# The centring and the weight of a closing LayerNorm, spread anew over VectorE, ScalarE and GpSimd

**Trace summary.** How to read it: one execution, slowest core, us unless ns; L and a number is a source line. 1 busy time by engine, 2 the same in 40 slices (tenths; PEclk the granted TensorE clock), 3 DMA queues, 4 the chain that set the end, 5 groups by cost and what they waited for, 6 DMA issues and landing times.

```text
span 736.2 us, 13890 instructions; the slowest of 8 cores (720.5 to 736.2 us)
## 1 busy us (share of the span) xinstructions
PE 621.5 (84%) x4180; PEld 307.1 (42%) x4180; DVE 546.6 (74%) x1409; ACT 333.5 (45%) x529; POOL 286.1 (39%) x188
## 2 busy tenths in 40 slices
PE   0145686898799999998999889999999999999973
PEld 0122343343344544454445444444445544444431
DVE  1001175967388898899999749987988998899987
ACT  0040143654344664454447444745644654445531
POOL 4001021452244444444456114543444454455442
PEclk9997698999799999999999989999999999999996
DMA  8999997699473234422735767642342223222322
GB/s 147 190 175 171 175 223 181 169 223 140 98 210 79 76 116 88 80 83 73 229 112 121 264 203 204 183 131 79 107 166 80 80 80 80 80 79 80 101 52 100
DMA packets 67225, 97.67 MB, mean 133 GB/s; under 512 B 43808, under 2 KB 49184, under 8 KB 64576
## 3 DMA queue, kind: packets, MB, share of 16 engines
q1 hardware_dynamic: 60352, 81.58, 41.0%
q0 software_dynamic: 6800, 15.21, 13.6%
HBM read 79.99 MB, written 24.38 MB: 142 GB/s over the span
## 4 chain that ended last, share of the span: by engine, by line
PE 50%; DVE 14%; another core or an unknown queue 10%; DMA 7%; issue 7%; SPq 5%; ACT 5%; DVEq 1%; POOL 0%; ACTq 0%; POOLq 0%
PE ps L309 26%; PE ps L356 10%; PE ps L326 6%; DMA xt<-wout 4%; SPq L1223 2%; DMA mixT<-mixed 2%; PE ps L344 2%; ACT Eb L708 2%; DVE rA L795 2%; DVE Sst L979 2%; DVE sg L810 2%; DVE scr L815 1%; PE ps L382 1%; DVE rc L832 1%
## 5 line engine op out<-in xcount | busy, mean ns | idle before, releaser
L356 PE MATMUL ps<-wog,mixT 128*128 128x512 bf16 x528 | 127.7, 397 | 15.0 <-DMA mixT<-mixed 7.8
L1065 POOL TENSOR_TENSOR qkr<-rA,rB 128x1024 bf16<-128x1024 f32 x33 | 83.1, 2517 | 101.1 <-DVE rB L803 101.1
L1046 POOL TENSOR_TENSOR ot<-ot,lnb_bc 128x1024 f32<-128x1024 f32 x32 | 75.6, 2361 | 94.4 <-ACT ot L675 57.5
L1052 POOL TENSOR_TENSOR scr<-scr,smalls_s 128x1 f32<-128x1 f32 x33 | 44.8, 1356 | 149.9 <-DVE scr L868 147.7
L356 PEld LDWEIGHTS ps<-wog,mixT 128*128 128x128 bf16 x528 | 53.1, 101 | 83.9 <-issue 27.8
L309 PE MATMUL ps<-wsb_vr,hT 128*128 128x512 bf16 x264 | 66.1, 395 | 4.1 <-DMA wsb_vr<-w_vr 4.1
L309 PE MATMUL ps<-wsb_ga,hT 128*128 128x512 bf16 x264 | 64.3, 387 | 3.1 <-DMA wsb_ga<-w_ga 3.1
L309 PE MATMUL ps<-wsb_gr,hT 128*128 128x512 bf16 x264 | 64.0, 386 | 2.6 <-DMA wsb_gr<-w_gr 2.6
L309 PE MATMUL ps<-wsb_kr,hT 128*128 128x512 bf16 x264 | 62.8, 381 | 3.2 <-DMA wsb_kr<-w_kr 3.2
L616 ACT ACTIVATE hT<-xT_s,condT 128x512 bf16<-128x512 f32 x64 | 46.4, 802 | 37.1 <-DVE condT L951 37.1
L309 PE MATMUL ps<-wsb_qr,hT 128*128 128x512 bf16 x264 | 62.7, 380 | 0.0
(11 more groups left out here) (151 smaller groups left out, 1111.3 us busy)
## 6 DMA issues: line engine op xcount, KB each, us to landing
xT_s<-xT SPq DMA_DIRECT2D x8, 2048.0 KB, 9.5
xt<-xp SPq DMA_DIRECT2D x32, 512.0 KB, 4.6
yp<-ot SPq DMA_DIRECT2D x31, 512.0 KB, 2.7
tabt<-tabs SPq DMA_DIRECT2D x33, 128.0 KB, 4.4
wog<-wada POOLq DMA_DIRECT2D x2, 1024.0 KB, 17.9
sld<-wada POOLq DMA_DIRECT2D x2, 1024.0 KB, 44.3
cch<-wada POOLq DMA_DIRECT2D x2, 1024.0 KB, 51.6
sld<-srT SPq DMA_DIRECT2D x8, 256.0 KB, 5.8
```

What stands on the lines that cost most here:

```text
L356: ins = e.matmul(bank(2 + nh), mixT[:, kc, :], wog[:, kc, nh * 512:(nh + 1) * 512], start=kc == 0, stop=kc == 7)
L1046: e.tensor_tensor(o, o, lnb_bc[:], ALU.add).then_inc(p_yout, 1)
L1052: e.tensor_tensor(rsl, vpl, smalls[:, 16:17], ALU.pow).then_inc(p_rsl, 1)
L1065: e.tensor_tensor(qkr[:].rearrange("p h d -> p (h d)"), rA[:], rB[:], ALU.add).then_inc(p_qk, 1)
```

**Starting point.**

- time, median of 3 runs: 743.28 us (731.68 to 746.84)
- span of the profiled execution, slowest core: 736.2 us (the eight cores 720.5 to 736.2)
- TensorE busy: 621.5 us, 84%
- VectorE busy: 546.6 us, 74%
- ScalarE busy: 333.5 us, 45%
- GpSimd busy: 286.1 us, 39%
- centring, L874, VectorE: 32 times, 1276 ns each
- bias, L1046, GpSimd: 32 times, 2361 ns each
- scaling, L675, ScalarE: 32 times
- chain that ended last: PE 50%, DVE 14%, issue 7%, ACT 5%, POOL 0%

**Computes.**

```python
h = x * (1 + scale) + shift              # adaLN, scale/shift/gate = silu(c) @ w_ada + b_ada
z = h @ w_in                             # 1024 -> 3328: q_a k_a v_a g_a q_r k_r v_r g_r
o_a = sliding_window_attention(q_a, k_a, v_a, sinks)          # window 128
o_r, S = retention_chunks(rotary(q_r), rotary(k_r), v_r, S)   # chunks of 128, 4 heads
o_r = group_norm(o_r) * gn_w
y = concat(o_a * silu(g_a), o_r * silu(g_r)) @ w_out
r = alpha * x + gate * y                 # (tokens, 1024), f32
mu = r.mean(-1); var = ((r - mu) ** 2).mean(-1)
out = (r - mu) * rsqrt(var + 1e-5) * ln_w + ln_b
```

**Patch.** The centring leaves VectorE. VectorE now writes the negated mean (`ngm`). ScalarE first multiplies it by 1/sqrt(var) into `shl`, waits for its own result, and scales the row with `shl` as bias, so that it computes (r - mu) * rstd in one pass. The weight `ln_w` is multiplied in by a new GpSimd instruction, ahead of the bias. The last tile's own path keeps its centring.

```diff
@@ semaphores a_shl, p_lnw and two scratch columns are new
+    ngm = scr[:, 76:77]
+    shl = scr[:, 77:78]
@@ ScalarE
         def scale_out(u):
             e.wait_ge(v_lnc, at(u))
             e.wait_ge(p_rsl, at(u))
-            e.activation(out=ot[:, u % 2, :], in_=ot[:, u % 2, :], func=AF.Copy, scale=rsl).then_inc(a_on, 1)
+            e.activation(out=shl, in_=ngm, func=AF.Copy, scale=rsl).then_inc(a_shl, 1)
+            e.wait_ge(a_shl, at(u))
+            e.activation(out=ot[:, u % 2, :], in_=ot[:, u % 2, :], func=AF.Identity, bias=shl, scale=rsl).then_inc(a_on, 1)
@@ VectorE, row_stats
-            if u > 0:
-                e.wait_ge(v_lnc, u)
             after_steps()
             step(e.bn_aggr(mv_ln, st_ln))
             after_steps()
             if u > 0:
                 e.wait_ge(p_rsl, u)
             e.tensor_scalar(vpl, mv_ln[:, 1:2], LN_EPS, None, ALU.add).then_inc(v_vpl, 1)
-
-        def row_centre(u):
-            o = ot[:, u % 2, :]
-            if u == 0:
-                e.wait_ge(d_ln, 32)
-            e.scalar_tensor_tensor(o, o, mv_ln[:, 0:1], lnw_bc[:], ALU.subtract, ALU.mult).then_inc(v_lnc, 1)
+            if u > 0:
+                e.wait_ge(a_shl, u)
+            e.tensor_scalar(ngm, mv_ln[:, 0:1], -1.0, None, ALU.mult).then_inc(v_lnc, 1)
@@ VectorE, in the loop over the tiles (and in the sample tile's own loop)
                     row_stats(u - 1)
-                    row_centre(u - 1)
@@ GpSimd
         def affine_bias(u):
             o = ot[:, u % 2, :]
             e.wait_ge(a_on, at(u))
+            if u == 0:
+                e.wait_ge(d_ln, 32)
+            e.tensor_tensor(o, o, lnw_bc[:], ALU.mult).then_inc(p_lnw, 1)
+            e.wait_ge(p_lnw, at(u))
             e.tensor_tensor(o, o, lnb_bc[:], ALU.add).then_inc(p_yout, 1)
```

More of the change, by code:

```diff
@@ L287, in build_program @@
     (a_ct, a_wo, a_esink, a_hT, a_T, a_kf, a_vf, a_vr, a_va, a_tg, a_Ec, a_Ep, a_Sbf, a_mixR, a_mixT, a_qkrT, a_on,
-     a_En, a_Ecc, a_Sbs, a_oT, a_uT) = sems(
+     a_En, a_Ecc, a_Sbs, a_oT, a_uT, a_shl) = sems(
         "a_ct a_wo a_esink a_hT a_T a_kf a_vf a_vr a_va a_tg a_Ec a_Ep a_Sbf a_mixR a_mixT a_qkrT a_on "
-        "a_En a_Ecc a_Sbs a_oT a_uT")
+        "a_En a_Ecc a_Sbs a_oT a_uT a_shl")
     (v_scT, v_scG, v_cond, v_g0, v_g1, v_gS, v_gnwf, v_hTs, v_P, v_gy0, v_gy, v_lnr, v_Ec, v_Ep, v_S, v_vpe, v_rot, v_gc, v_mixA, v_vpl,
@@ L294, in build_program @@
         "v_sg v_lnc v_En v_Ecc v_Snw v_last v_step")
-    p_ones, p_qk, p_ks, p_rstd, p_rsl, p_vm4, p_yout = sems("p_ones p_qk p_ks p_rstd p_rsl p_vm4 p_yout")
+    p_ones, p_qk, p_ks, p_rstd, p_rsl, p_vm4, p_lnw, p_yout = sems("p_ones p_qk p_ks p_rstd p_rsl p_vm4 p_lnw p_yout")
     def pe_program(e):
@@ L1030, in dve_program @@
                         row_stats(u - 1)
-                    if it == 8:
-                        row_centre(u - 1)
                     if it == 13:
```

**Predicted.** TensorE was taken to bound tiles with extra projection chunks, VectorE the twelve or so without. A 13 us gain less 3.6 and 2 us gave about 7 us, from 743.3 to 736 us, 8 chances in 10 between 724 and 749 us.

**Effect.** New time over old: 0.9888, so faster.

| | before | after |
|---|---|---|
| time, median of 5 runs | 743.28 us (730.91 to 746.84) | 724.19 us (721.63 to 743.21) |
| span of the slowest core, profiled execution | 736.2 us | 720.1 us |
| VectorE busy | 546.6 us | 521.0 us |
| GpSimd busy | 286.1 us | 336.2 us |
| ScalarE busy | 333.5 us | 346.5 us |

The ratio is 0.9888, 95% interval 0.9843 to 0.9933: 1.1% faster, within 2%. On the 730.91 us of the lowest run before, 1.1% is about 8 us.

A forecast was written before the change was run, and what follows sets the result against it.

The forecast's parts named there:

- twelve tiles without a chunk at 1.1 us each: VectorE, tiles without extra projection chunks: centring gone (1.2 us on the path), negated mean back (0.1 us), about 13 us gained.
- GpSimd's root of the row variance: GpSimd L1052: 1.40 us beside the centring, 0.56 us alone; should fall and pay for ScalarE's small extra instruction.
- GpSimd's wait ahead of the sum that completes the rotation: GpSimd, gap from 680.21 to 683.86 us before L1065: swallows most of the added 2.35 us pass and 0.2 us wait.
- 18 chunk tiles 0.2 us each for late transposes: Rotation's sum ends at most some tenths later, ahead of TensorE's transposes; 0.2 us in each of 18 chunk tiles, 3.6 us.
- VectorE's eps addition: VectorE L825 seems to wait for GpSimd's long instruction; the later start can hold it 0.3 us longer.
- The longer pass: End of the program: GpSimd's longer pass can hold the last tile up by about 2 us.
- The strongest way to the other side: Rival: GpSimd's two passes hold VectorE's two-operand SBUF instructions or L1065 0.7 us in 32 tiles, 22 us, giving 752 us.
- 13 less 3.6 less 2: Whole kernel: VectorE's gain less chunk-tile charge less last-tile charge, about 7 us.
- The 736 us: Whole kernel: forecast time, about 7 us below 743.3 us.

**Why the prediction held, and where single steps missed.**

The main cause: VectorE's 1.27 us centring stood on the path wherever VectorE had no idle time, and it is gone. Tiles without an extra projection chunk and without idle time on VectorE fell from 16.63 to 15.59 us. With 1.29 us of other VectorE work (row statistics) put back in the same place of the changed kernel, and nothing else changed, they went back to 16.73 us and the kernel took 743.0 us in one run, against 730.5 to 733.8 us for the kernel before in the same series. Two tiles that ran at a lower granted clock are 8.9 us longer there than before, and the others sum to 4.5 us above before. So the cause is read from the lengths of the tiles, and the whole time agrees with it. The 33 tiles are counted from 0 below.

- **The forecast took twelve tiles without a chunk at 1.1 us each, about 13 us.** The mechanism was right, the size was off. Of eleven such tiles five gave the full 1.04 us, three gave 0.69, two gave 0.4 to 0.6, and tile 18 gave nothing. Four tiles with one chunk, which were forecast to give nothing, gave 0.36 us each. All these together are 9.7 us. In the 0.69 us tiles TensorE took over as the limit: when ScalarE's extra step for the bias was left out of the changed kernel, VectorE was 0.39 us quicker there, and then waited 0.40 us for TensorE's output projection.
- **GpSimd's root of the row variance was to fall from 1.40 us towards 0.56 us, once no centring runs beside it.** It did, from 44.8 to 20.5 us in all. It was no source of the gain: with VectorE's time put back and the root still at 0.56 us the gain was gone.
- **GpSimd's wait ahead of the sum that completes the rotation was to swallow most of the second pass.** Right for the tiles without a chunk, and tighter than thought: in tile 30 the sum begins 8.62 us after the tile's start before and after. With the pass alone added to the kernel before, such tiles stayed at 16.63 to 16.74 us; with it left out of the changed kernel they stayed at 15.59.
- **The forecast charged 18 chunk tiles 0.2 us each for late transposes.** This step failed. Seven of them, with two or three chunks, changed by 0.0 us; two more changed by +0.24 and -0.28 us, and are as long with the pass left out. The pass is paid for elsewhere, on a path that the forecast did not follow: it delays the root of the group statistics by 2.2 us, ScalarE waits for it, and where ScalarE then modulates eight pieces of input (5.7 us) it reaches the copy of the rotated queries and keys late. In tile 18 TensorE waited 2.46 us for that copy, against 0.22 before, and in tile 15 it waited 0.76 us, against none. Tiles 15 and 19 are 0.92 and 0.81 us longer for it, and tile 18 lost the gain that it would have had: 17.16 us, and 15.60 without the pass. With the pass left out of the changed kernel, tiles 15, 18 and 19 are 3.1 us shorter together and the end 0.7 us. That the 3.1 us come near the 3.6 us charged is luck: they lie in other tiles and have another cause.
- **VectorE's eps addition was to wait for GpSimd's long instruction, 0.3 us longer with the later start.** Right: from 12.4 to 21.0 us over 33, 0.26 us each. It ends when the pass ends. Leaving out ScalarE's bias step brought it to 15.2 us, leaving out the second pass did not (20.7 us), so most of the growth is that the pass starts later, and not that there are two; the other 2.8 us of the 8.6 were not traced by a run. In tiles that TensorE limits it costs nothing. The Trainium skill, "SBUF — State Buffer", section "SBUF: two separate sides", says that VectorE with two SBUF inputs and GpSimd hold a shared pair of ports as an exclusive lock for a whole instruction. These runs agree: the addition of 128x4, 0.16 us alone, took up to 0.99 us beside the pass on seven of the eight cores of the changed kernel, while 1.29 us of row statistics, one input, left the root at 0.56 us.
- **The longer pass was to hold the last tile up by about 2 us.** Too much: the last stretch went from 27.2 to 27.8 us, and was 27.1 us with the pass left out. The last tile keeps its centring on VectorE, and that took 1.93 us beside GpSimd's second pass, against 1.28 us before and with the pass left out: these 0.65 us are most of the price.
- **The strongest way to the other side, both engines held 0.7 us in every tile, 752 us,** did not come: the second pass alone cost 0.8% (ratio 1.0079), in three tiles, at the end, and through the clock.

So the sum was forecast as 13 less 3.6 less 2, 7 us. It came as 9.7 of gain less 1.9 in tiles 15, 18 and 19 and 0.6 at the end, 7.2 us, with some tenths more or less in other tiles, and the ratio of 0.9888 says about 8 us. That the total was so near is in part luck: the gain was taken 3.3 us too high, and the two charges together 3.1 us too high.

The absolute figure is luck of another kind. The 736 us were counted from the median of 743.3 us before. The measured median is 724.19 us, just inside the lower bound of the range, 724 us, although the change is worth only about 8 us. Counted from the lowest run before, 730.9 us, the same 7 us give 724 us.

**What to carry to other kernels.**

In a loop where two engines take turns as the limit, work taken from one counts only in the tiles where that engine has no idle time, and only up to the margin of the other; measure tile by tile, not by the share of busy time. Work given to an engine that idles was free here as long as it fitted the idle time in front of what others wait for: follow every result that it delays, here the group root, to the longest block of in-order work behind it on the next engine. To tell whether the gain is the time taken off an engine or an instruction beside it that became shorter, put back as much work of another kind in the same place.

**What the runs showed of the hardware.**

- Small scratch instructions are held by long neighbours. GpSimd's root of 128x1 took 1.40 us beside VectorE's two-input centring and 0.56 us beside single-input statistics of the same length (1.27 and 1.29 us). The centring of the last tile took 1.28 us with no pass under way and 1.93 us when it started during GpSimd's 128x1024 pass, 0.85 us before that ended.
- TensorE's clock can make a short wait dear, and not evenly. In tile 19, after TensorE's 2.3 to 2.5 us wait for the copy of the rotated queries and keys, the granted clock of the tile was 1.00 on seven of eight cores with the whole change (18.8 us) and 0.92 on the other (21.2 us). It was 0.92 to 0.94 on five cores with the pass added to the kernel before, on six without ScalarE's bias step, and on all eight with VectorE's time put back. In the two kernels where that wait was 0.22 us or less (the kernel before, and the changed kernel without GpSimd's second pass) it was 1.00 on all cores. The clock of other tiles, 13 and 16, was under 1.00 on some cores of these two as well. TensorE behind the wait, with VectorE's time put back, timeline of core 4:

```profile
472.98 0.38 PE L374 MATMUL ps<-qkrT 128*128 128x128 bf16 x4 [2.45 <-ACT qkrT L657]
...
473.96 3.57 PE L311 MATMUL ps<-wsb_qr,hT 128*128 128x512 bf16 x8
...
477.81 1.89 PE L311 MATMUL ps<-wsb_kr,hT 128*128 128x512 bf16 x8
```

One microsecond behind the wait eight matmuls took 3.57 us, at a granted clock of 0.50; some 4 us later eight took 1.89 us, at 1.00: the two levels, 1.2 and 2.4 GHz. What decides on which cores it falls was not settled; the length of the wait does not tell them apart (with the pass added to the kernel before, 2.29 to 2.46 us on the five cores with the lower clock and 2.31 to 2.45 us on the three without).
